# Eight experts written out instead of looped, and the end of the last one rearranged: a hybrid decoder step on one core

### Which function is being tuned?

```python
def swiglu(x, w_gu, w_down):
    F = w_down.shape[-2]                                   # 3584
    gu = x @ w_gu
    return (jax.nn.silu(gu[..., :F]) * gu[..., F:]) @ w_down

def moe_swiglu(x, w_router, w_gu, w_down):
    logits = jnp.einsum('btd,de->bte', x, w_router)
    top_val, top_idx = lax.top_k(logits, TOP_K)            # 2 of 8
    gates = jax.nn.softmax(top_val, axis=-1)
    combine = jnp.einsum('btk,btke->bte', gates, jax.nn.one_hot(top_idx, N_EXP))
    y = jnp.zeros_like(x)
    for e in range(N_EXP):
        y = y + combine[..., e:e + 1] * swiglu(x, w_gu[e], w_down[e])
    return y

def layer_norm(x, g, b):
    mu = jnp.mean(x, axis=-1, keepdims=True)
    var = jnp.mean(jnp.square(x - mu), axis=-1, keepdims=True)
    return (x - mu) * lax.rsqrt(var + LN_EPS) * g + b

# end of layer 1
f = moe_swiglu(x, moe_router[j], moe_w_gu[j], moe_w_down[j])
x = layer_norm(ALPHA * x + f, ln2_g[i], ln2_b[i])
```

### Which lines change?

The loops over experts 0 to 6 become Python loops, so that their instructions are written out seven times on SyncE, ScalarE, VectorE and TensorE. In the last expert the six additions of gathered rows (`add_pick`) stand after units 17, 21, 25, 29, 33 and 37 instead of after units 17 to 22. Its last hidden block is turned one unit earlier, between its two preceding down units, and split on ScalarE and VectorE ahead of the last unit's weights. In the final norm, the row sums come from the last additions (`accum_out`), ScalarE sums the squares of the centered rows, VectorE centers and scales the rows by the weights meanwhile, and the statistics instructions are gone.

```diff
-            with sp.Fori(0, NE - 1) as e:          # the same on act, dve and pe
+            for e in range(NE - 1):
...
 # ScalarE, lone_expert
                 for off in range(first, UNITS - 2):
                     after_unit(t, off)
+                    if off == UNITS - SPLITS - 1:
+                        hidden_T(t, NG - 1)
                     if off + SPLITS < UNITS:
                         unit_hi(t, off + SPLITS)
-                hidden_T(t, NG - 1)
...
 # ScalarE, final norm
-                act.wait_ge(sig("fin_var"), n + 1)
-                act.activation(rs3[0:np_, tt:tt + 1], mv[0:np_, tt, 1:2], ACT.Sqrt, bias=eps_ln[0:np_, :]).then_inc(sig("fin_root"), 1)
+                act.wait_ge(sig("fin_mean"), n + 1)
+                step(act.activation(squares[0:np_, :], acc[0:np_, tt, :], ACT.Square, bias=mv[0:np_, tt, 1:2], accum_out=rs3[0:np_, tt:tt + 1]))
+                act.activation(rs3[0:np_, tt:tt + 1], rs3[0:np_, tt:tt + 1], ACT.Sqrt, bias=eps_ln[0:np_, :], scale=1.0 / D).then_inc(sig("fin_root"), 1)
...
 # VectorE, add_y
-                    dve.scalar_tensor_tensor(v, ps[r, 2 * tt:2 * tt + 2, :], gate_now[r, tt:tt + 1], v, ALU.mult, ALU.add).then_inc(sig("summed"), 1)
+                    dve.scalar_tensor_tensor(v, ps[r, 2 * tt:2 * tt + 2, :], gate_now[r, tt:tt + 1], v, ALU.mult, ALU.add, accum_out=mv[r, tt, 0:1]).then_inc(sig("summed"), 1)
...
 # VectorE, lone_expert
                     after_expert_unit(t, off)
+                    if off == UNITS - SPLITS - 1:
+                        hidden_T(t, NG - 1)
                     if off + SPLITS < UNITS:
                         unit_lo(t, off + SPLITS)
-                    if isinstance(t, int) and 17 <= off < 23:
-                        add_pick(*divmod(off - 17, 3))
-                hidden_T(t, NG - 1)
+                    if isinstance(t, int) and off >= 17 and (off - 17) % 4 == 0:
+                        add_pick(*divmod((off - 17) // 4, 3))
...
 # VectorE, final norm
             for t in range(3):
                 r = slice(0, P if t < TT else NS)
-                for i in range(2):
-                    step(dve.bn_stats(stats[r, t, i, :], rows[t][:, 512 * i:512 * i + 512]))
-                step(dve.bn_aggr(mv[r, t, :], stats[r, t].rearrange("p a b -> p (a b)")))
-                dve.sem_inc(sig("fin_var"), 1)
+                step(dve.tensor_scalar(mv[r, t, 1:2], mv[r, t, 0:1], -1.0 / D, None, ALU.mult))
+                dve.sem_inc(sig("fin_mean"), 1)
             dve.wait_ge(sig("ln_bc_landed"), 32)
-            for n, t in enumerate((0, 1, 2)):
+            scaled = [x1r[0:P if t < TT else NS, t, :] for t in range(3)]
+            for t in range(3):
                 r = slice(0, P if t < TT else NS)
-                dve.wait_ge(sig("fin_root"), n + 1)
+                ins = dve.scalar_tensor_tensor(scaled[t], rows[t], mv[r, t, 1:2], ln_bc[r, 0, :], ALU.add, ALU.mult)
+            step(ins)
+            for t in range(3):
+                r = slice(0, P if t < TT else NS)
+                dve.wait_ge(sig("fin_root"), t + 1)
                 step(dve.reciprocal(rs3[r, t:t + 1], rs3[r, t:t + 1]))
-                step(dve.scalar_tensor_tensor(rows[t], rows[t], mv[r, t, 0:1], ln_bc[r, 0, :], ALU.subtract, ALU.mult))
-                dve.scalar_tensor_tensor(rows[t], rows[t], rs3[r, t:t + 1], ln_bc[r, 1, :], ALU.mult, ALU.add).then_inc(sig("fin_ready"), 1)
+                dve.scalar_tensor_tensor(rows[t], scaled[t], rs3[r, t:t + 1], ln_bc[r, 1, :], ALU.mult, ALU.add).then_inc(sig("fin_ready"), 1)
...
 # TensorE, lone_expert
-                    if u == TURN:
+                    if u == TURN - 1:
                         transpose_h(t, NG - 1)
```

More of the change, by code:

```diff
@@ L526, in hybrid_step @@
         y_sent = nc.dram_tensor("y_sent_rows", [(NE + 1) * CAP, D], F32, kind="Internal").ap()
-        stats = place(3, 2, 6, base=r0 + 206)
         mv = place(3, 2, base=r0 + 242)
+        squares = place(D, base=lent0)
         rs3 = place(3, base=r0 + 248)
@@ L1256, in _ @@
                 unit_hi(0, off)
-            with act.Fori(0, NE - 1) as e:
+            for e in range(NE - 1):
                 for off in range(2, UNITS + 2):
@@ L1903, in _ @@
                 unit_lo(0, off)
-            with dve.Fori(0, NE - 1) as e:
+            for e in range(NE - 1):
                 for off in range(2, UNITS + 2):
@@ L2678, in _ @@
                 expert_unit(0, u, 1)
-            with pe.Fori(0, NE - 1) as e:
+            for e in range(NE - 1):
                 for u in range(2, TURN):
```

### Where does the old version spend its time?

How to read it: one execution, slowest core, us unless ns; L and a number is a source line. 1 busy time by engine, 2 the same in 40 slices (tenths; PEclk the granted TensorE clock), 3 DMA queues, 4 the chain that set the end, 5 groups by cost and what they waited for, 6 DMA issues and landing times.

```text
span 1754.9 us, 23216 instructions
## 1 busy us (share of the span) xinstructions
PE 1673.3 (95%) x8744; PEld 1395.6 (80%) x8745; DVE 1244.3 (71%) x1176; ACT 954.8 (54%) x836; POOL 88.7 (5%) x105
## 2 busy tenths in 40 slices
PE   7999989799999999889999999999999999999994
PEld 4688877799999778558888888888888888888873
DVE  2447764565565403458888888888888888889996
ACT  0345112333333333147777777777777777777762
POOL 3100400000000100010000000000000000000300
PEclk9999999999999998889999999999999999999997
DMA  6724102689874622549999999999999999999990
GB/s 228 228 96 155 41 25 85 237 283 317 288 222 149 227 79 91 192 149 398 378 364 394 365 372 393 370 377 385 354 395 375 365 393 362 381 384 369 390 361 27
DMA packets 217428, 484.51 MB, mean 276 GB/s; under 512 B 7606, under 2 KB 38475, under 8 KB 217315
## 3 DMA queue, kind: packets, MB, share of 16 engines
q1 hardware_dynamic: 205648, 439.99, 69.2%
q0 software_dynamic: 10880, 41.36, 6.9%
q10 hardware_dynamic: 830, 2.21, 0.3%
HBM read 452.43 MB, written 31.24 MB: 276 GB/s over the span
## 4 chain that ended last, share of the span: by engine, by line
PE 89%; DVE 6%; issue 2%; ACT 2%; DMA 0%; ACTq 0%; DVEq 0%; SPq 0%
PE ps L1965 85%; PE ps L1962 4%; DVE split_w L1295 2%; DVE sb L1295 1%; ACT split_w L1176 1%; DVE sb L1871 0%; ACT sb L1223 0%; DMA sb<-in_x_sample 0%; ACT sb L1240 0%; DVE sb L1937 0%; DVE sb L1945 0%; DVE sb L1946 0%; DVE sb L1655 0%; DVE sb L1862 0%; ACT sb L1085 0%
## 5 line engine op out<-in xcount | busy, mean ns | idle before, releaser
L1295 DVE TENSOR_TENSOR split_w<-half_slots,split_w 128x2048 fp32r<-128x2048 f32 x330 | 753.0, 2290 | 183.1 <-ACT split_w L1176 104.5
L1965 PE MATMUL ps<-split_w,split_xe 128*128 128x512 f32 x2688 | 638.5, 393 | 7.4 <-DVE split_w L1295 6.7
L1176 ACT ACTIVATE split_w<-half_slots 128x2048 fp32r<-128x2048 f32 x288 | 551.4, 1920 | 167.3 <-PE ps L1965 167.0
L1965 PEld LDWEIGHTS ps<-split_w,split_xe 128*128 128x128 f32 x2688 | 500.1, 188 | 115.8 <-DVE split_w L1295 11.6
L1965 PE MATMUL ps<-sb 128*128 128x264 f32 (+8 forms) x1976 | 416.8, 371 | 29.8 <-ACT sb L1085 4.4
L1965 PEld LDWEIGHTS ps<-sb 128*128 128x128 f32 (+4 forms) x1976 | 317.2, 190 | 119.9 <-issue 56.5
L1965 PE MATMUL ps<-split_w,split_he 128*128 128x512 f32 x1344 | 316.5, 391 | 3.0 <-DVE split_he L1295 3.0
L1965 PEld LDWEIGHTS ps<-split_w,split_he 128*128 128x128 f32 x1344 | 252.7, 189 | 56.4 <-DVE split_he L1295 4.1
L1965 PE MATMUL ps<-x_hi,split_w 128*128 128x264 f32 x896 | 164.2, 285 | 4.4 <-DVE x_lo L1295 4.4
L1965 PEld LDWEIGHTS ps<-x_hi,split_w 128*128 128x128 f32 x896 | 139.6, 190 | 4.6 <-issue 4.6
L1093 ACT ACTIVATE split_w<-half_slots 128x2048 fp32r<-128x2048 f32 x42 | 80.3, 1914 | 93.8 <-PE ps L1965 93.8
(11 more groups left out here) (239 smaller groups left out, 634.4 us busy)
## 6 DMA issues: line engine op xcount, KB each, us to landing
half_slots<-in_moe_w_gu SPq DMA_DIRECT2D x184, 1024.0 KB, 7.0
half_slots<-in_moe_w_down SPq DMA_DIRECT2D x104, 1024.0 KB, 7.4
late_half<-in_moe_w_gu SPq DMA_DIRECT2D x40, 1024.0 KB, 7.0
half_slots<-in_ffn_w_gu SPq DMA_DIRECT2D x28, 1024.0 KB, 7.5
half_slots<-in_ffn_w_down SPq DMA_DIRECT2D x14, 1024.0 KB, 6.2
sb<-in_a_w_in SPq DMA_DIRECT2D x6, 2048.0 KB, 8.4
sb<-in_w_out SPq DMA_DIRECT2D x4, 2048.0 KB, 7.9
x_sent_rows<-sb POOLq DMA_DIRECT2D x4, 2048.0 KB, 12.2
```

The source lines that it names most:

```text
L1176: act.activation(split_w[:, off % SPLITS, 0, :], halves[half], ACT.Copy).then_inc(sig("unit_hi"), 1)
L1295: return dve.tensor_tensor(o, x0, x1, op)
L1965: return pe.matmul(o, l, r, start=start, stop=stop)
```

### What were the times without the change?

| what | value |
|---|---|
| time, median of 3 runs | 1754.42 us (1753.69 to 1755.46) |
| the profiled execution: its own time, its span | 1756.61 us, 1754.9 us |
| busy share of the span: PE, PEld, DVE, ACT, POOL | 95%, 80%, 71%, 54%, 5% |
| chain that ended last, by engine | PE 89%, DVE 6%, issue 2%, ACT 2% |
| window 800 to 900 us (first expert): PE, DVE, ACT busy, DMA share | 100.00, 86.22, 76.15 us, 1.03 |
| window 1000 to 1100 us: PE, DVE, ACT busy, DMA share | 99.20, 86.92, 75.30 us, 1.02 |
| window 1650 to 1680 us: PE, DVE busy | 28.60, 28.79 us of 30 |
| window 1720 to 1730 us: PE busy, granted TensorE clock | 8.16 us of 10, 0.83 |
| window 1740 to 1755 us: PE, DVE busy | 0.00, 11.71 us of 15 |
| instructions fetched (q8 and q14) | 0.75 MB and 0.20 MB |

### What was expected?

TensorE was taken to set the pace from 800 us on. Turns 4.5, additions 2.0, the end 2.5 and norm 3.5 sum to 12.5 us, 1754.4 to 1742 us, range 1737.5 to 1748.

### What happened to the run time?

The time fell from 1754.14 to 1736.63 us (medians of four runs each; before 1753.69 to 1755.46, after 1728.65 to 1738.33). The profiled execution took 1737.42 us with a span of 1735.6 us; 21,212 instructions ran instead of 23,216, and 1.16 and 0.27 MB of instructions were fetched (q8, q14).

A forecast was written before the change was run, and what follows sets the result against it.

The forecast's parts named there:

- the size of a turn: Expert loop's turns: six TensorE waits of 0.80 us, 4.8 us in all, vanish with the table reload; 4.5 us counted.
- The last expert: Last expert's additions spread and its hidden block turned earlier: 2.0 and 2.5 us, 4.5 us in the forecast table.
- the end: Last hidden block turned earlier: most of TensorE's 1.84 us wait and slow 7.36 us go, about 1 us returns; 2.5 us gained.
- the spread additions: Last expert: six additions of 1.28 us each, spread over 24 units, should mostly hide; 2.0 us of 2.4 gained.
- The norm: Final norm: statistics give way to tiny scalings, squares hide under row passes; 4.5 us less, 3.5 counted.
- The strongest rival: Expert stage: fetching six more body copies stalls 3 us in each, ending at about 1760 us; chance of slower 0.07.

### Why was the prediction too small: the stall was read from the list of waits, not from the period?

**Main cause of the gain.** In the looped kernel ScalarE loaded the Silu table anew in every pass of the loop (1.28 us), at each turn, from one expert to the next, right behind the copy of the finished expert's result (1.0 us). The copy alone fits; with the load ScalarE comes too late. With only ScalarE's loop written out the expert stage (first matmul of the first expert to the end of the last one's) fell from 965.71 to 956.24 us, and all four loops gave the same 956.26 us; with the other three written out and ScalarE's kept it stayed at 965.91 us. With 1.3 us of meaningless copies put in the load's place, the changed kernel's expert stage grew from 952.58 to 959.74 us, and the experts' period from 118.53 to 119.74 us, about the looped kernel's 119.70. So about 7.8 us of the 19.3 us between the two spans come from ScalarE's loop and its loads (six turns, 7.0 us, and the first expert's entry, 0.8 us); the last expert gave 5.3 us, the norm 3.7, and 2.4 lie ahead of the experts.

Of the tables, the Trainium skill, "ScalarE activation tables: per-element evaluation and per-set limits", section "Table sets in the compiler and the runtime", says that the back end places the loads block by block. The traces agree: seven loads in the expert stage of the looped kernel (one ahead of the first Silu and one at each of six turns), one in the kernel written out. The Trainium skill, "ScalarE: Activation LUTs", section "What ACT_TABLE_LOAD costs", gives about 1283 ns for a load, and with a drain of about 1380 ns some 2.66 us for every switch to another set. The traces agree with the first, 1.28 us, but show no drain: the load ahead of the norm's first root, a switch from another set, ended at 1725.76 us, and the root began at 1725.78 us.

**The step that failed: the size of a turn.** The prediction took six turns at the 0.80 us that the list of waits showed, 4.8 us, and counted 4.5. A turn cost 1.17 us. The trace of the kernel before held it. These are lines of that trace, matmuls and then a weight load:

```profile
1011.58 8.32 PE L1965 MATMUL ps<-split_w,split_xe 128*128 128x512 f32 x36
1020.70 5.82 PE L1965 MATMUL ps<-split_w,split_xe 128*128 128x512 f32 x24 [0.80 <-DVE split_w L1295]
1026.35 0.60 PE L1962 MATMUL ps<-sb 128*128 128x128 f32 x4
...
1029.54 5.60 PE L1965 MATMUL ps<-split_w,split_he 128*128 128x512 f32 x24
1034.98 8.33 PE L1965 MATMUL ps<-split_w,split_xe 128*128 128x512 f32 x36
1043.15 0.60 PE L1962 MATMUL ps<-sb 128*128 128x128 f32 x4
```

```profile
1023.50 2.59 PEld L1965 LDWEIGHTS ps<-split_w,split_xe 128*128 128x128 f32 x12 [0.21 <-DVE split_w L1295]
```

From their start to the next one's, the 36 matmuls ahead of the wait took 9.12 us, where the 36 without a wait took 8.17; and the 24 behind it, two units of twelve, took 5.65 us, where 24 without a wait took 5.44. Together (9.12 - 8.17) + (5.65 - 5.44) = 1.16 us. The first difference, 0.95 us, is more than the listed 0.80 because that counts from a modelled end, which without a wait lies 0.16 us behind the next start (8.33 against 8.17). The second, 0.21 us, is a second unit that came late: it is listed for the weight loads and for no matmul. In the kernel written out the same sixty matmuls run in one piece, here at its first turn, 13.60 us against 14.77:

```profile
888.63 13.76 PE L1970 MATMUL ps<-split_w,split_xe 128*128 128x512 f32 x60
902.23 0.60 PE L1967 MATMUL ps<-sb 128*128 128x128 f32 x4
```

The first expert's entry, 0.8 us, was not counted at all: the expert stage begins at 765.08 us, not at about 795 us as said ahead of the prediction, and the waits were read from 800 us on. Before and after:

```profile
775.24 1.28 ACT L1240 ACT_TABLE_LOAD   x1 [0.88 <-PE ps L1965]
...
781.31 5.80 PE L1965 MATMUL ps<-split_w,split_xe 128*128 128x512 f32 x24 [0.75 <-DVE split_w L1295]
```

```profile
772.00 1.28 ACT L1240 ACT_TABLE_LOAD   x1
```

In the loop the first load began 10.16 us after the first matmul, behind a wait of 0.88 us for TensorE, and written out 9.35 us after it, behind none; TensorE's wait of 0.75 us at 781.31 us went with it.

**The last expert: right, and slightly larger.** Forecast 4.5 us, measured 5.28. Turning the hidden block one unit earlier cut the time from the start of the two units before the last block to that block's start from 7.88 to 6.86 us: 1.02 us. The wait is 0.57 instead of 1.84 us, held up by the addition that VectorE does just ahead of the block's low half, as foreseen, but by less than the 1 us that was set down for it. The last 24 matmuls became 1.62 us faster, so the end gave 2.64 us where 2.5 were forecast. The other 2.64 us are what the spread additions gave up to that point, forecast at 2.0: the last expert's five waits around them, 2.38 us in all, are down to 0.4, so here too the stretch gained more than the list of waits shows. No run takes the two parts of the change to the last expert one by one; the split is read from the traces.

**A sum that came right partly by luck.** The 1.62 us were put down to the wait of 1.84 us ahead of these matmuls. In the kernel before, and with the loops but ScalarE's written out, TensorE stood for 1.84 us, and behind it the granted clock fell for part of the matmuls to 0.50, that is 1.2 GHz (in the kernel before it is 0.50 in each microsecond from 1725 to 1727 us, and 1.00, that is 2.4 GHz, up to 1724 and again from 1728). With the loops alone written out, and with ScalarE's alone, TensorE stood for 1.83 us, and the clock stayed at 1.00 in each microsecond of the same matmuls. The last 24 matmuls, first with the loops but ScalarE's written out, then with ScalarE's alone:

```profile
1722.56 7.38 PE L1965 MATMUL ps<-split_w,split_he 128*128 128x512 f32 x24 [1.84 <-DVE split_he L1295]
```

```profile
1714.84 5.74 PE L1965 MATMUL ps<-split_w,split_he 128*128 128x512 f32 x24 [1.83 <-DVE split_he L1295]
```

So the wait alone does not bring the clock down. Each of these is one execution, and what decides it stays open: the 1.62 us came with either part of the change and only once, and may come and go without it.

**The norm: right size, for two reasons that nearly cancel.** Forecast 3.5 us out of a possible 4.5; measured 3.74. With the loops put back the same norm gained 5.07 us, more than the 4.5. Written out, VectorE stands 1.69 us ahead of the centering passes (1.66 in the kernel with the added copies); with the loops it stands 0.15 us, and from the start of the last addition to these passes it takes 2.84 us instead of 4.13. The arithmetic of the norm is the same in both, so the 1.3 us go with writing out. The old norm shows no such cost: with the loops alone written out what follows the expert stage took 23.8 us, against 24.1 before. What VectorE stood for is not shown. Instructions that had to be fetched first would be a guess: no packet of the instruction queues (q8, q14) began between 1723.6 and 1725.4 us, while VectorE stood from 1723.72 to 1725.41 us; one began just before and one after. The output transfers, for which among other things the prediction held 1 us back, cost no more than before: the last one was issued 2.3 us ahead of the span's end before and 2.2 us after.

**The strongest rival did not come.** Feared were stalls of 3 us in each of six more copies of the code, for want of instructions. Instructions fetched rose from 0.95 to 1.43 MB, and in the expert stage TensorE waited for nothing but hidden rows, 1.0 us in all. The Trainium skill, "Runtime: NRT & Kernel Launch", section "Instruction fetch mechanics", says that fetching runs ahead in order and that a taken branch to code outside of the pages at hand stalls. The traces of these loops show no such stall: with ScalarE alone written out, and SyncE, VectorE and TensorE branching back at each turn, the period was 118.52 us, as with all four written out (118.53).

**What is left.** 2.43 us of the spans' difference lie ahead of the first expert, in code that the change does not touch. Over seven traces the first expert's first matmul came between 762.65 and 767.13 us: at 765.08 and 762.86 with all four loops kept, at 764.34 and 764.03 with some of them written out, and at 762.65, 764.96 and 767.13 with all four. The three groups overlap, so an effect of the change is not to be seen in it. The parts that the change explains sum to 16.9 us, where 12.5 were forecast: 2.5 of the difference lie in the turns, 0.8 in the entry, 0.8 in the last expert and 0.2 in the norm. The medians differ by 17.5.

### What carries over to other kernels?

Look in a hardware loop for what the compiler puts into each pass, above all a load of a function table, and write out the one engine that has it: here ScalarE's loop gave all the gain of the four. Take the cost of a stall from the period between two equal markers in a stretch with and one without it, not from the listed idle time, which showed 0.80 of 1.17 us. Add up waits from the stage's very beginning, and don't credit a slow stretch behind a wait to that wait until a trace shows the one without the other.

### What did the runs show of the hardware?

A wait of 0.80 us ahead of one matmul cost 1.17 us, since the unit behind it came late too. The same wait of TensorE, 1.83 to 1.84 us, was followed by a granted clock of 0.50 (1.2 GHz) for part of the next 24 matmuls in two kernels and by 1.00 (2.4 GHz) throughout in two others. A table load took 1.28 us, and the next activation began 0.02 us behind it. With seven experts written out, three VectorE passes that are the same in both kernels began 1.3 us later behind the last addition (4.13 against 2.84 us), while TensorE's only waits from 770 us to the end of the expert stage, 1.0 us in all, were for split hidden rows.
